# Level masks applied on VectorE at the first product, key mask folded into the bias table

### Which function is being tuned?

```python
def neighbourhood_attention(q, k, v, rpb):
    ...
    col_start = np.clip(cols - kw // 2, 0, GRID_W - kw)
    col_idx = col_start[:, None] + np.arange(kw)[None, :]
    ...
        s = jnp.einsum('brchd,bricjhd->bhrcij', q_blk, k_win).astype(jnp.float32) * scale
        bias = rpb[:, dr[:, None, :, None], dc[None, :, None, :]]
        s = s + bias.astype(jnp.float32)[None]
        p = jax.nn.softmax(s.reshape(s.shape[:4] + (kh * kw,)), axis=-1).reshape(s.shape)
...
def rwkv7_bidir(p, ...):
    ...
    def step(S, inp):
        r_t, w_t, k_t, v_t, kk_t, akk_t = inp
        sa = jnp.einsum('zbhij,zbhj->zbhi', S, kk_t)
        S = S * w_t[..., None, :] - sa[..., :, None] * akk_t[..., None, :] + v_t[..., :, None] * k_t[..., None, :]
        return S, jnp.einsum('zbhij,zbhj->zbhi', S, r_t)
```

### What was edited?

The mask product on GpSimd and its tiles go. TensorE reads the unmasked NT in the first product, and VectorE multiplies by the level's mask as it takes W from the banks, now for both groups. X is block diagonal at each level, so masking the result is the same as masking NT. The key mask is laid out in the bias table ahead of the launch, so its table, its transfer and the 16 additions on GpSimd go too. GpSimd's key products of direction 0 for the next trip no longer wait behind level work in its stream.

```diff
@@ -489,7 +489,6 @@
         vw = sb("v_windows", [P, NT, 2, C])
         qw = sb("q_window", [P, NPAIR, ROWS * QC])
         tab = sb("bias_table", [P, 2, 2 * ROWS, KC])
-        mask = sb("mask_table", [P, NT, KC])
         nmax = sb("neg_max", [P, NPAIR, 2])
         sums = sb("exp_sums", [P, NPAIR, 2])
         rec = sb("recip_sums", [P, NPAIR, 2])
...
@@ -614,7 +610,6 @@
                   .then_inc(bias_in[k % 2], 16)
 
             lora_parts(0)
-            sp.dma_start(mask[:, :, :], ext["c_att_mask"].rearrange("p (t k) -> p t k", t=NT)).then_inc(c_in, 16)
             lora_parts(1)
             for k in range(NSTEP):
                 table(k)
...
@@ -632,16 +627,6 @@
             pool.memset(reset[:, :], 1.0).then_inc(rst, 1)
             pool.wait_ge(rst, 1)
             pool.memset(reset[:, :].rearrange("p (c t) -> p c t", t=L)[:, :, 0:1], 0.0).then_inc(rst, 1)
-            pool.wait_ge(c_in, 48)
-
-            def table(k):
-                if k >= NSTEP:
-                    return
-                pool.wait_ge(bias_in[k % 2], 16 * (k // 2) + 16)
-                pool.tensor_tensor(tab[:, k % 2, :, :], tab[:, k % 2, :, :],
-                                   mask[:, k // NPAIR:k // NPAIR + 1, :].to_broadcast([P, 2 * ROWS, KC]), ALU.add)\
-                    .then_inc(tabd, 1)
-
             def key_products(m, z):
 
                 pool.wait_ge(kready, 2 * m + z + 1)
...
@@ -651,32 +636,14 @@
                 pool.tensor_tensor(KD[z][:, :], (kds, Ps)[z][:, :], E3[:, :], ALU.mult).then_inc(prodp, 1)
                 pool.tensor_tensor(AD[z][:, :], aa[:, z, :], E3[:, :], ALU.mult).then_inc(prodp, 1)
 
-            wide = lambda ap: ap.unsqueeze(1).to_broadcast([P, 8, L])
-            flat = lambda ap: ap.rearrange("p n h t -> p (n h) t")
-
-            def level(it, i, g):
-                pool.tensor_tensor(flat(NTl[g][:, :, :, :]), flat(NTm[:, g, :, :, :]), wide(lvmask[i + 1]), ALU.mult)\
-                    .then_inc(ntl, 1)
-
             def trip(it, nxt):
                 previous_trip(pool, it)
-                for g in range(2):
-                    key = ("NT", g)
-                    pool.wait_ge(B.free_sem(key), B.after(it, key))
-                    level(it, 0, g)
                 if it == 0:
                     for t in range(NT):
                         pool.wait_ge(Q.free_sem(("v", t)), Q.after(0, ("v", t)))
                 pool.tensor_copy(VS[:, :, :], VN[:, :, ds(P * it, P)]).then_inc(vsd, 1)
-                for i in range(LV):
-                    if i < LV - 1:
-                        for g in range(2):
-                            pool.wait_ge(wf[g], 2 * (LV * it + i) + 2)
-                            level(it, i + 1, g)
-                        table(NPAIR * it + i + 1)
-                    if nxt and i == 2:
-                        key_products(it + 1, 0)
                 if nxt:
+                    key_products(it + 1, 0)
                     q_window(it + 1)
                     key_products(it + 1, 1)
 
...
@@ -695,7 +662,6 @@
                         .then_inc(qwd, 1)
 
             q_window(0)
-            table(0)
             for z in range(2):
                 key_products(0, z)
             for it in range(NPAIR):
...
@@ -718,7 +684,7 @@
                     pe.wait_ge(Q.free_sem(key), Q.before(0, key))
                     return Q.tile(key)
 
-                pe.wait_ge(c_in, 48)
+                pe.wait_ge(c_in, 32)
                 dst = bank(("ks",))
                 for p in range(NPAIR):
                     pe.wait_ge(sqd, p + 1)
...
@@ -857,12 +823,13 @@
                     for g in range(2):
                         copied(("T", lv - 1, g))
                         if i == 0:
-                            copied((("NT", 0), ("K",))[g])
-                        pe.wait_ge(ntl, 2 * (LV * it + i) + g + 1)
+                            copied(("NT", g))
+                            if g == 1:
+                                copied(("K",))
                         for n in range(4):
                             for b in range(2):
                                 for h in range(2):
-                                    ins = pe.matmul(banks[half[b], 2 * g + h, L * n:L * n + L], NTl[g][half[h], n, b, :],
+                                    ins = pe.matmul(banks[half[b], 2 * g + h, L * n:L * n + L], NTm[half[h], g, n, b, :],
                                                     XT[g][half[h], n, b, :], start=True, stop=True)
                                     if n == 3 and b == 1:
                                         ins.then_inc(wf[g], 1)
...
@@ -1085,10 +1052,6 @@
                         for g in range(2):
                             take(flat(XT[g]), ("T", lv - 1, g))
                         soft(i - 1)
-                    act.wait_ge(wf[1], 2 * (LV * it + i) + 2)
-                    act.activation(W1[1][:, :, :, :].rearrange("p n h t -> p h n t"),
-                                   banks[:, 2:4, 0:4 * L].rearrange("p h (n t) -> p h n t", t=L), ACT.Copy)\
-                       .then_inc(w1d[1], 1)
                     if i:
                         take(pT[:, (i - 1) % 2, :, :].rearrange("p q k -> p (q k)"), ("aT", i - 1))
                     if nxt and i in (1, 4):
...
@@ -1198,7 +1161,7 @@
                     key = ("aS", u)
                     k = NPAIR * it + u
                     dve.wait_ge(B.fill_sem(key), B.count(it, key))
-                    dve.wait_ge(tabd, k + 1)
+                    dve.wait_ge(bias_in[k % 2], 16 * (k // 2) + 16)
                     if k == 0:
                         for i in range(2 * NT):
                             dve.wait_ge(Q.free_sem(("vw", i)), Q.after(0, ("vw", i)))
...
@@ -1247,9 +1210,12 @@
                 before_add = [(0,), (2,), (3,), (5,), ()]
                 after_add = [(1,), (), (4,), (6,), ()]
                 for i, lv in enumerate(range(2, NLEV + 1)):
-                    dve.wait_ge(wf[0], 2 * (LV * it + i) + 2)
-                    dve.tensor_copy(W1[0][:, :, :, :].rearrange("p n h t -> p h n t"),
-                                    banks[:, 0:2, 0:4 * L].rearrange("p h (n t) -> p h n t", t=L)).then_inc(w1d[0], 1)
+                    for g in range(2):
+                        dve.wait_ge(wf[g], 2 * (LV * it + i) + 2)
+                        dve.tensor_tensor(W1[g][:, :, :, :].rearrange("p n h t -> p h n t"),
+                                          banks[:, 2 * g:2 * g + 2, 0:4 * L].rearrange("p h (n t) -> p h n t", t=L),
+                                          lvmask[i + 1].unsqueeze(1).unsqueeze(1).to_broadcast([P, 2, 4, L]), ALU.mult)\
+                           .then_inc(w1d[g], 1)
                     if i >= 2:
                         weighted(i - 2)
                     prep(*before_add[i])
...
@@ -1264,7 +1230,6 @@
                 prep(7)
                 weighted(NPAIR - 1)
                 dve.wait_ge(gcd, it + 1)
-                dve.wait_ge(ntl, 2 * LV * it + 2 * LV)
                 for b in range(2):
                     key = ("KV", b)
                     dve.wait_ge(B.fill_sem(key), B.count(it, key))
...
@@ -2521,26 +2486,20 @@
     return np.concatenate(out, axis=1).astype(np.float32)
 
 
-def attention_mask():
-
-    base = np.array([window(jt) for jt in range(NT)])
-    qc = QC * np.arange(NT)[:, None, None] + np.arange(QC)[None, :, None]
-    kc = base[:, None, None] + np.arange(KC)[None, None, :]
-    start = np.clip(qc - WIN // 2, 0, GRID - WIN)
-    m = np.where((kc >= start) & (kc < start + WIN), 0.0, -1e30).astype(np.float32)
-    return np.broadcast_to(m.transpose(1, 0, 2)[None], (ROWS, QC, NT, KC)).reshape(P, NT * KC)
-
-
 def attention_bias(rpb):
 
+
     wide = np.pad(rpb, ((0, 0), (0, 0), (KC, KC)))
-    out = np.empty((NT, NPAIR, ROWS, QC, 2, ROWS, KC), np.float32)
+    out = np.full((NT, NPAIR, ROWS, QC, 2, ROWS, KC), -1e30, np.float32)
     for jt in range(NT):
         for r in range(ROWS):
             for c in range(QC):
-                first = window(jt) - QC * jt - c + WIN - 1 + KC
-                part = wide[:, ROWS - 1 - r:2 * ROWS - 1 - r, first:first + KC]
-                out[jt, :, r, c] = part.reshape(2, 2, 2, ROWS, KC).transpose(0, 2, 1, 3, 4).reshape(NPAIR, 2, ROWS, KC)
+                col = QC * jt + c
+                keys = min(max(col - WIN // 2, 0), GRID - WIN) - window(jt)
+                first = window(jt) + keys - col + WIN - 1 + KC
+                part = wide[:, ROWS - 1 - r:2 * ROWS - 1 - r, first:first + WIN]
+                out[jt, :, r, c, :, :, keys:keys + WIN] = part.reshape(2, 2, 2, ROWS, WIN).transpose(0, 2, 1, 3, 4)\
+                    .reshape(NPAIR, 2, ROWS, WIN)
     return out.reshape(NT * NPAIR, P, 2 * ROWS * KC)
 
 
```

More of the change, by code:

```diff
@@ L525, in mixer @@
         NTm = sb("nt", [P, 2, 4, 2, L])
-        NTl = [sb(f"nt_level{g}", [P, 4, 2, L]) for g in range(2)]
         X = [sb(f"x{g}", [P, 4, 2, L]) for g in range(2)]
@@ L556, in mixer @@
         qwd = sem("q_window_done")
-        tabd = sem("table_done")
```

(2 more changed lines are left out.)

### What does the profiler show before the change?

How to read it: one execution, slowest core, us unless ns; L and a number is a source line. 1 busy time by engine, 2 the same in 40 slices (tenths; PEclk the granted TensorE clock), 3 DMA queues, 4 the chain that set the end, 5 groups by cost and what they waited for, 6 DMA issues and landing times. The chain is left out here.

```text
span 1800.8 us, 34185 instructions
## 1 busy us (share of the span) xinstructions
PE 1660.0 (92%) x12595; PEld 1347.3 (75%) x12596; DVE 1502.3 (83%) x1716; ACT 1116.8 (62%) x1098; POOL 285.2 (16%) x188
## 2 busy tenths in 40 slices
PE   5999678877979799999999999999999999999993
PEld 4887467666857478888888888888888888888882
DVE  3654776877567589999999999999999999999994
ACT  4342453432432477777777777777777777777773
POOL 0000352423300202111211111111112111211110
PEclk9999798999979599999999999999999999999997
DMA  5321100100033799999999999999999999999993
GB/s 163 96 88 44 35 28 3 29 9 21 14 136 135 249 352 374 364 381 382 371 366 381 381 370 374 382 384 357 381 379 379 359 382 372 380 364 380 381 374 110
DMA packets 207615, 473.06 MB, mean 263 GB/s; under 512 B 18743, under 2 KB 29445, under 8 KB 207341
## 3 DMA queue, kind: packets, MB, share of 16 engines
q1 hardware_dynamic: 197164, 442.51, 66.7%
q0 software_dynamic: 9792, 27.28, 6.8%
q10 hardware_dynamic: 576, 2.10, 0.3%
HBM read 454.12 MB, written 26.08 MB: 267 GB/s over the span
## 5 line engine op out<-in xcount | busy, mean ns | idle before, releaser
L1995 DVE TENSOR_TENSOR moe_w_lo<-w_raw,moe_w_hi 128x2048 fp32r<-128x2048 f32 x384 | 867.4, 2286 | 51.3 <-ACT moe_w_hi L1991 50.5
L1991 ACT ACTIVATE moe_w_hi<-w_raw 128x2048 fp32r<-128x2048 f32 x384 | 735.7, 1917 | 118.4 <-PE bank L2012 114.4
L2009 PE MATMUL bank<-moe_w_hi,moe_x_hi 128*128 128x512 f32 x1024 | 406.1, 397 | 1.0 <-DVE moe_w_lo L1995 1.0
L2012 PE MATMUL bank<-moe_w_lo,moe_x_hi 128*128 128x512 f32 x1024 | 400.4, 391 | 0.0
L2010 PE MATMUL bank<-moe_w_hi,moe_x_lo 128*128 128x512 f32 x1024 | 399.7, 390 | 0.0
L2012 PEld LDWEIGHTS bank<-moe_w_lo,moe_x_hi 128*128 128x128 f32 x1024 | 192.7, 188 | 41.2
L2009 PEld LDWEIGHTS bank<-moe_w_hi,moe_x_hi 128*128 128x128 f32 x1024 | 192.9, 188 | 40.5 <-DVE moe_w_lo L1995 1.2
L2010 PEld LDWEIGHTS bank<-moe_w_hi,moe_x_lo 128*128 128x128 f32 x1024 | 193.1, 189 | 38.2
L2074 POOL DMA_INDIRECT moe_x_gathered<-hn_rows,moe_gather_rows x32 | 71.1, 2221 | 890.9 <-DVE moe_gather_rows L2062 889.9
L2009 PE MATMUL bank<-moe_w_hi,moe_a_hi 128*128 128x512 f32 x512 | 208.8, 408 | 1.4 <-DVE moe_a_lo L2046 1.4
L2012 PE MATMUL bank<-moe_w_lo,moe_a_hi 128*128 128x512 f32 x512 | 200.1, 391 | 0.0
(11 more groups left out here) (326 smaller groups left out, 2235.3 us busy)
## 6 DMA issues: line engine op xcount, KB each, us to landing
w_raw<-in_expert_w_up SPq DMA_DIRECT2D x512, 512.0 KB, 8.9
w_raw<-in_expert_w_down SPq DMA_DIRECT2D x256, 512.0 KB, 8.8
proj_w_raw<-in_w_in SPq DMA_DIRECT2D x36, 384.0 KB, 3.2
mixer_bias_table<-in_att_bias SPq DMA_DIRECT2D x16, 256.0 KB, 2.6
x<-in_w_o SPq DMA_DIRECT2D x8, 512.0 KB, 5.1
sum_rows<-x SPq DMA_DIRECT2D x5, 512.0 KB, 5.3
x<-in_x ACTq DMA_DIRECT2D x4, 512.0 KB, 6.3
x<-in_x SPq DMA_DIRECT2D x4, 512.0 KB, 4.4
```

The costliest lines, as they stand in the source:

```text
L1991: act.activation(w_hi[:, j % RING, :], raw[:, j % RAW, :], ACT.Copy).then_inc(hi_w[j % RING], 1)
L1995: eng.tensor_tensor(w_lo[:, j % RING, :], raw[:, j % RAW, :], w_hi[:, j % RING, :].bitcast(F32), ALU.subtract)\
L2009: pe.matmul(out, s_hi[:, k, :], w_hi[:, j % RING, w], start=first, stop=False)
L2012: ins = pe.matmul(out, s_hi[:, k, :], w_lo[:, j % RING, w], start=False, stop=ends)
```

### How fast was the old version?

| | us |
|---|---|
| kernel before, median of 3 | 1805.07 (1803.65 to 1807.13) |
| profiled execution, its own time | 1802.53 |
| its span | 1800.8 |
| PE busy | 1660.0 (92%) |
| DVE busy | 1502.3 (83%) |
| ACT busy | 1116.8 (62%) |
| POOL busy | 285.2 (16%) |

### Did it help?

The edit saved 1.5% of the run time.

The kernel after took 1778.3 us (median, 1777.14 to 1780.15), the one before 1804.94 us beside it: a ratio of 0.9852, with a 95% interval of 0.9835 to 0.9869, so 26.6 us less. The forecast was 1792, and 1784 at the lowest.

The account below looks back on a forecast made before the run. VectorE was taken to set the pace in the mixer's levels, lengthened by GpSimd's work beside it. 26 - 10.4 - 3 - 1 + 1.5 = 13 us less gave 1792 us, range 1784 to 1802; faster by over 0.2%: 0.86.

Parts of the forecast that it names:

- The lengthened operations, 26 us: Mixer trips preparing a successor: VectorE's SBUF-only operations run long beside GpSimd's; excess over short forms, 26 us over three trips.
- One product (of r, 10.6 us before): VectorE's L1168 in the preparation: half its excess, 3.2 us, goes; the other half meets GpSimd's key products, which stay.
- The second copy on VectorE, 10.4 us: Mixer levels: VectorE gains the second masked copy, 5 x 0.69 = 3.5 us a trip, 10.4 over three preparing trips.
- 3 us of waits: Mixer levels: VectorE waits for the second first product, behind TensorE's attention values; about 0.5 us in some levels, 3 in all.
- 1 us in the last trip: Last mixer trip, without preparation: the extra copy mostly fits VectorE's idle time; charged 1 us.
- The start, 1.5 us: Mixer start: the first matmul waits for the mask's transfer; without it about 1.5 us gained.
- The strongest way to the other side: Mixer: excess not GpSimd's, or freed time falls into waits; 20 added copies all on the path; slower given 0.06.
- Its worst case, 13.8 us more: Mixer: all 20 added copies on the path, 20 x 0.69 = 13.8 us; 1818 us, or 1810 with a part regained.

### Why was the prediction wrong in its size?

The forecast was 1792 us, 13 us less than before; the change gave 26.6. The direction was right, and so was the mechanism of the gain. The charge for the added copies and the waits that come with them was wrong, the gain at the start was wrong, and the effect of TensorE's clock was not in the sum.

**The main cause of the measured outcome** is that GpSimd's level products and additions no longer run beside VectorE in the mixer's passes (a pass: first product, copy, second product, addition; five in each of the four trips). VectorE's operations on SBUF got 25.5 us shorter by it, and TensorE, which in front of its second products had waited 20.5 us for VectorE's copy, waited 8.4 us. With GpSimd's 40 level products and its table-sized additions put back into the changed kernel, written to a tile that nobody reads, and its key products in their old place between them, the kernel took 1802.5 us, as before the change (ratio 1.000, 0.9983 to 1.0017), though VectorE still made both masked copies and nobody waited for GpSimd's products. Leaving out the additions of the key mask alone made the kernel before 11.8 us faster (0.9907 to 0.9959). What the level products and the key products' place are worth each by themselves, no run shows.

**The lengthened operations, 26 us: right.** The forecast took the excess of VectorE's preparation steps over their short forms in the start of the mixer, 26 us over three trips, as GpSimd's doing. They shrank by 25.5 us (busy time of the scan 11.5 to 7.3 us, of the steps to the middles 6.3 to 1.0, 4.0 to 1.0 and 3.5 to 0.5, of the products behind them 4.9 to 2.1, 4.8 to 2.1, 10.6 to 7.3 and 4.1 to 2.9). One product (of r, 10.6 us before) was said to lose only half of its excess, and did so: next to GpSimd's remaining key products it still takes 1.75 us, and 0.68 us away from them. Operations that read one operand from a bank held 0.69 us throughout. The Trainium skill, "SBUF — State Buffer", section "Who interferes with whom", says that a VectorE instruction with two SBUF inputs, or a copy or tensor_scalar in one of its two-port modes, and a GpSimd instruction that reads SBUF exclude each other for a whole instruction, whichever came first. The trace agrees: an addition on 128x7 elements took 1.18 us before, beside an addition of GpSimd of 1.26 us, and 0.17 us after; and GpSimd's operations ran long as well where VectorE was first (2.18 us for an addition whose shortest was 1.25).

**The second copy on VectorE, 10.4 us, with 3 us of waits and 1 us in the last trip: wrong: with GpSimd idle it cost nothing that shows.** This is the step that failed. It charged 0.69 us for each added copy as if VectorE still were the last in each pass once GpSimd's load was off it. It wasn't, in most of them. With the copy back on ScalarE (which then wrote zeros, so that part of the solve was left out) and GpSimd idle, the passes of the three trips took 104.8 us against 104.3 with it on VectorE, and the kernel 1775.5 us against 1778.3, which is not apart within their intervals (ratios 0.9811 to 0.9871 and 0.9835 to 0.9869); a cost of 13 us would show. The last trip got 0.6 us shorter in its passes, not 1 us longer. A pass in which VectorE prepares nothing took 7.28 us before the change and 7.28 after, and the changed kernel's passes 2 to 4 took 7.2 to 7.5 in the trips that prepare: they had come down to the pace of the chain itself, in which VectorE has idle time for the copy. The copies' busy time rose by 12.5 us, while the idle time before the additions fell by 13.7 and that before the copies rose by 5.9. This is shown with GpSimd idle only. With its work put back, VectorE's operations were 18.3 us longer but the passes 25.6, so there the second copy may have cost something; no run separates that from the lower clock. The pace of the chain is also why the 25.5 us of shorter operations didn't count in full: in two of the three trips the third pass grew, from 6.52 to 7.37 us, though its operations lost 1.1 us. TensorE no longer was ahead when it began: VectorE waited 0.27 us for the first product before, and 0.61 after.

**TensorE's clock: not in the sum.** In the fourth pass VectorE was so late (3.75 us without a matmul) that the granted clock fell: 0.62 in the 4.5 us that follow, and the three groups of products there took 1.91, 1.11 and 1.42 us, against 1.15, 0.66 and 1.15 after the change, where the wait was 0.34 us and the granted clock stayed at 1.00. That is 1.5 us a trip, an estimate of 4.5 in all from these durations. That such a wait brings it without GpSimd, an added stall shows: 3.6 us of VectorE's own work before the copy, with GpSimd idle, made TensorE wait 3.96 us, the clock fall to 0.50, and the kernel 15.6 us longer, 5.2 us a trip. How long a wait it takes, the runs leave open: one of 1.72 us was followed by 0.50, one of 2.27 us by 1.00. The Trainium skill, "TensorE: Matmul & The Clock Gate", section "What's actually happening", says that the array's clock is gated by how busy TensorE has been, between 1.2 and 2.4 GHz; the granted clock here takes these two levels.

**The start, 1.5 us: wrong, it gave nothing.** The forecast took 1.5 us of the first matmul's wait for the mask table's transfer as gained. It no longer waits for that table but for the small selection table in front of it; the wait ended 0.6 us earlier, and the matmuls behind it ran at a lower granted clock (0.58 against 0.70). The first pass began 51.05 us into the mixer before and 51.45 after.

So the forecast had 26 us of gain less 14.4 for copies and waits and plus 1.5 for the start. The runs show 25.5 us of shorter operations and about 4.5 us by the clock, with a copy that was free and a start that gave nothing. Of these 30 us the passes of the three trips got 24.8 shorter, and the span 24.2. The other 5 us are only what is left over in this sum: 1.7 of them are the third passes that grew, the rest was not traced. That the clock's share and this loss nearly cancel, so that 26 alone would have been a good forecast, is luck. The strongest way to the other side, that the long operations were not GpSimd's doing, is ruled out by the run that put GpSimd's work back. Its worst case, 13.8 us more than 1805, is 1819 us and not 1818.

### What carries over to other kernels?

An engine that nobody waits for isn't free: before giving GpSimd work because it is idle, look at VectorE's operations of one line, by form, where GpSimd runs and where it doesn't; a mean far above the shortest is the price, here 25.5 us of VectorE's time beside the 80 us that GpSimd's busy time fell by (285.2 to 205.4). When work moves to an engine whose load falls in the same change, price it by the pace of the loop without that load (here the trip that prepares nothing, 7.28 us a pass), not by its duration. And a wait of TensorE costs more than itself where the granted clock falls behind it (3.6 us of stall cost 5.2).

### What did the runs show of the hardware?

A step on 128x8 elements that takes 0.17 us alone took up to 1.18 us beside a GpSimd operation of 1.26 us, so the smallest operations lost the most for their length: the three lines of steps to the middles whose means changed, 2.5 us of work in the kernel after, took 13.8 before. A mask applied as a broadcast factor while VectorE empties a bank was free: 687 ns for 128x512 against 690 for the plain copy. And 3.6 us of stall cost 5.2 us a trip by the median times, and 6.0 by the passes of the profiled execution.
